# Later selections of the second token block, and value quads that start at dot 96 instead of 80

### What does this kernel compute?

```python
def peer_ffn(t, w_q, sub_keys, u_tab, v_tab):
    ...
    sv, si = lax.top_k(s, PEER_TOPK)
    cand_s = (sv[:, :, 0, :, None] + sv[:, :, 1, None, :]).reshape(...)
    cand_i = (si[:, :, 0, :, None] * PEER_N_KEYS + si[:, :, 1, None, :]).reshape(...)
    top_s, pos = lax.top_k(cand_s, PEER_TOPK)
    idx = jnp.take_along_axis(cand_i, pos, axis=-1)
    g = jax.nn.softmax(top_s, axis=-1)
    def expert_chunk(args):
        xc, ic, gc = args
        u = u_tab[ic]
        act = jax.nn.gelu(jnp.einsum('cd,chkd->chk', xc, u).astype(jnp.float32))
        w = (gc * act).astype(xc.dtype)
        return jnp.einsum('chk,chkd->cd', w, v_tab[ic])
```

### Which lines change?

The value quads start at dot 96 (`EARLY`), and `TAIL_QUAD` is 54 to match. Selections 8 to 15 move from dots 51, 58, ... 100 to dots 54, 65, 76, 87, 97, 104, 111 and 118, and the gate normalisations with them. Hot pairs, most index and weight transfers, and the last join come 16 dots later; a few transfers at the end are held at dots 250 to 255. ScalarE's exponentials and gelus are placed anew among the up chunks.

```diff
-EARLY = 5 * TOPK
-TAIL_QUAD = 58
+EARLY = 6 * TOPK
+TAIL_QUAD = 54
...
-INDEX_UP = {19: 0, 26: 1}
+INDEX_UP = {19: 0, 27: 1}
...
-SELECT_DOTS = {7 * w - 5: w for w in range(1, HEADS)}
-UP_EXP = {1: 4, 5: 5, 9: 6, 13: 7, 18: 8, 22: 9, 27: 10, 31: 11}
-UP_GELU = {3: 0, 11: 1, 20: 2, 28: 3}
-HOT_DOTS = tuple(106 + 3 * b for b in range(GB))
-LAST_JOIN_DOT = 155
+SELECT_DOTS = {(7 * w - 5 if w < PH else 54 + 11 * (w - PH) if w < 12 else 97 + 7 * (w - 12)): w for w in range(1, HEADS)}
+UP_EXP = {1: 4, 4: 5, 8: 6, 11: 7, 16: 8, 22: 9, 28: 10}
+UP_GELU = {3: 0, 9: 1, 17: 2, 25: 3}
+HOT_DOTS = tuple(122 + 3 * b for b in range(GB))
+LAST_JOIN_DOT = 171
...
-INDEX_OUT = {54 + 12 * w: w for w in range(HEADS)}
-INDEX_IN = {66 + 12 * w: w for w in range(HEADS)}
-NORM_DOTS = {max(8 * w - 2, w + 1): w for w in range(HEADS)}
-WEIGHTS_OUT = {max(18 + 16 * w, 68 + 12 * w): w for w in range(HEADS - 1)}
-WEIGHTS_IN = {max(21 + 16 * w, 78 + 12 * w): w for w in range(HEADS - 1)}
+INDEX_OUT = {(54, 68)[w] if w < 2 else 70 + 12 * w: w for w in range(HEADS)}
+INDEX_IN = {(66, 82)[w] if w < 2 else min(82 + 12 * w, 255): w for w in range(HEADS)}
+NORM_DOTS = {(max(8 * w - 2, w + 1) if w < PH else 60 + 11 * (w - PH) if w < 12 else 104 + 7 * (w - 12)): w for w in range(HEADS)}
+WEIGHTS_OUT = {max(18 + 16 * w, 84 + 12 * w): w for w in range(HEADS - 1)}
+WEIGHTS_IN = {min(94 + 12 * w, 254): w for w in range(HEADS - 1)}
...
-                if k == TAIL_QUAD:
+                if k == 4 * HEADS - 6:
                     row_weight(HEADS - 1)
...
             dots_gelu(4)
+            gate_exp(11)
             gate_exp(12)
+            dots_gelu(5)
             gate_exp(13)
-            dots_gelu(5)
             gate_exp(14)
+            dots_gelu(6)
             gate_exp(15)
-            for w in range(6, HEADS):
-                if w == 9:
+            for w in range(7, HEADS):
+                if w == 10:
                     for q in range(4):
                         gain_rows(q)
-                if w == 10:
+                if w == 11:
                     for q in range(4):
                         acc_out(q)
                 dots_gelu(w)
```

### Where does the old version spend its time?

One profiled execution on the slowest core, in us unless ns is written; L12 is line 12 of the kernel. 1 busy time (PEld: TensorE's weight loads), 2 busy tenths in 40 slices (PEclk: granted clock), 3 DMA queues, 4 the chain that ended last, 5 costly groups with the idle time before them and its releaser, 6 DMA issues.

```text
span 1717.5 us, 18722 instructions
## 1 busy us (share of the span) xinstructions
PE 1334.3 (78%) x6900; PEld 937.9 (55%) x6900; DVE 1195.2 (70%) x2071; ACT 191.7 (11%) x401; POOL 878.8 (51%) x603
## 2 busy tenths in 40 slices
PE   6878997999999999974347676667776667777766
PEld 4437786887888888861013343434443434445532
DVE  7869898876599999997768788864453444434442
ACT  2013664002111111120000000000000000000000
POOL 3401232332244544546678888875555556455652
PEclk8999998999999999996767676788998889889988
DMA  9998887899798889969899999999999999999997
GB/s 380 421 420 312 319 328 296 363 422 364 301 367 344 305 347 386 351 261 393 327 378 372 367 402 386 393 377 407 389 416 403 408 385 408 404 379 405 404 368 307
DMA packets 108084, 633.90 MB, mean 369 GB/s; under 512 B 29130, under 2 KB 29386, under 8 KB 32458
## 3 DMA queue, kind: packets, MB, share of 16 engines
q0 software_dynamic: 73728, 397.69, 58.5%
q1 hardware_dynamic: 34272, 235.09, 34.3%
HBM read 769.84 MB, written 2.10 MB: 449 GB/s over the span
## 4 chain that ended last, share of the span: by engine, by line
DMA 29%; PE 25%; DVE 17%; POOL 15%; issue 13%; ACT 1%; POOLq 0%; DVEq 0%; SPq 0%; ACTq 0%
DMA ada_ring<-in_peer_u,lru_sq 21%; PE ps L830 13%; PE ps L626 9%; DVE ada_ring L1257 6%; DMA ada_ring<-in_w_ada 5%; POOL ada_ring L567 5%; DVE ada_ring L1623 3%; POOL w_ring L589 3%; POOL hT L589 2%; POOL mixedT L589 2%; POOL keys_sb L589 2%; DMA ada_ring<-in_peer_v,sqsum 1%; POOL mixer L589 1%; DMA w_ring<-in_w_chunks 1%; PE ps L798 0%
## 5 line engine op out<-in xcount | busy, mean ns | idle before, releaser
L567 POOL DMA_INDIRECT ada_ring<-in_peer_u,lru_sq x230 | 385.0, 1674 | 362.6 <-DVE picks L1623 286.0
L1623 DVE CUSTOM_DVE_ANT_0 ada_ring<-ada_ring,first 128x2048 f32<-128x2048 f32 x128 | 290.1, 2290 | 308.1 <-DMA ada_ring<-in_peer_u,lru_sq 308.1
L927 PE MATMUL ps<-keys_sb,mixer 128*32 128x512 f32 x248 | 158.7, 801 | 158.7 <-DMA w_ring<-in_peer_v,sqsum 158.7
L1623 DVE CUSTOM_DVE_ANT_0 ada_ring<-ada_ring,silu_row 128x2048 f32<-128x2048 f32 x102 | 230.2, 2288 | 62.7 <-DMA ada_ring<-in_peer_u,lru_sq 62.7
L927 PE MATMUL ps<-hT,mixer 128*32 128x512 f32 x496 | 158.8, 799 | 145.3 <-DMA mixedT<-in_peer_v,sqsum 145.3
L1257 DVE CUSTOM_DVE_ANT_0 ada_ring<-ada_ring,silu_row 128x2048 f32<-128x2048 f32 x96 | 226.4, 2369 | 31.6 <-DMA ada_ring<-in_w_ada 30.6
L895 PE MATMUL ps<-mixer,w_ring 128*128 128x256 f32 x1024 | 229.4, 382 | 5.8 <-DVE x2T L1663 5.8
L895 PEld LDWEIGHTS ps<-mixer,w_ring 128*128 128x128 f32 x1024 | 192.0, 190 | 50.4 <-issue 18.0
L626 PE MATMUL ps<-hT,w_ring 128*128 128x256 f32 x960 | 214.8, 384 | 3.2 <-DMA w_ring<-in_w_chunks 2.4
L626 PEld LDWEIGHTS ps<-hT,w_ring 128*128 128x128 f32 x960 | 183.1, 193 | 30.2 <-DMA w_ring<-in_w_chunks 2.8
L927 PEld LDWEIGHTS ps<-hT,mixer 128*32 128x32 f32 x496 | 39.6, 141 | 244.6 <-issue 244.6
(11 more groups left out here) (262 smaller groups left out, 1697.8 us busy)
## 6 DMA issues: line engine op xcount, KB each, us to landing
ada_ring<-in_w_ada SPq DMA_DIRECT2D x96, 1024.0 KB, 9.0
w_ring<-in_dense SPq DMA_DIRECT2D x55, 1024.0 KB, 8.9
w_ring<-in_w_chunks SPq DMA_DIRECT2D x48, 1024.0 KB, 9.4
w_ring<-in_w_qkv SPq DMA_DIRECT2D x16, 640.0 KB, 11.1
mixer<-in_dense SPq DMA_DIRECT2D x9, 1024.0 KB, 9.1
ada_ring<-in_peer_u,lru_sq POOLq DMA_INDIRECT x230, 12.7
x2T<-in_xT SPq DMA_DIRECT2D x1, 2048.0 KB, 8.1
first<-in_gates SPq DMA_DIRECT2D x1, 1024.0 KB, 14.2
```

The source lines that it names most:

```text
L567: g.indirect_dma_start(u_rows[u_slot(n)], None, peer_u, bass.IndirectOffsetOnAxis(ap=u_idx[:, n:n + 1], axis=0), bounds_check=NKEY * NKEY ...
L927: last = mm(bank[ACC_BANKS[q]][g_ * GROUP:(g_ + 1) * GROUP, :], value_w[w % 2][:, at_:at_ + GROUP], v_rows[quad_set(k) * 4 + g_][:, q * 51 ...
L1623: v.tensor_tensor_reduce(u_rows[slot], u_rows[slot], h_token[t], 1.0, 0.0, ALU.mult, ALU.add, dots[t][:, m:m + 1]).then_inc(s_u_used, 1)
```

### How fast was the old version?

| what | before |
|---|---|
| median of three runs | 1725.51 us |
| the profiled execution, its time and its span | 1719.41 us, 1717.5 us |
| PE busy | 1334.3 us (78%) |
| DVE (VectorE) busy | 1195.2 us (70%) |
| POOL (GpSimd) busy | 878.8 us (51%) |
| DMA moved, mean rate | 633.90 MB, 369 GB/s |
| chain that ended last | DMA 29%, PE 25%, DVE 17%, POOL 15%, issue 13% |

### Did it help?

The edit cost 0.61% of the run time.

| | before | after |
|---|---|---|
| median time | 1727.62 us | 1739.32 us |
| runs, lowest to highest | 8, 1721.47 to 1733.69 us | 8, 1732.64 to 1742.11 us |
| ratio to before | | 1.0061, 95% interval 1.0038 to 1.0084 |
| the profiled execution's span | 1717.5 us | 1731.9 us |
| VectorE, GpSimd busy | 1195.2, 878.8 us | 1195.0, 881.9 us |

The account below looks back on a forecast made before the run. The prediction took the DMA engines as the bound, so only their idle time counts: 11 us gained in the up stage, less 2, 2 and 3, gives 4 us, from 1725.5 to about 1721; it predicted 1720 us, range 1708 to 1733.

Parts of the forecast that it names:

- a sum of 4 us gained: Whole kernel: 11 - 2 - 2 - 3 = 4 us gained, from 1725.5 to about 1721.
- the end: Last dots: dot 254 waits for the weight row after quad 54, third value slots for dot 255; 3 us lost.
- what bounds the kernel: Where the change acts, DMA engines run short, bytes stay; only DMA idle time removed or added counts.
- the gain in the up stage: By 760 us: dot 86 reached instead of 80, six more gathers, 4.6 MB, some 11 us at 400 GB/s.
- the dip at 740 to 760 us: DMA share 0.48: GpSimd queued dot 80's gather, then stands until the value gather at 760.38; dense up work must end first.
- the price of the late start: From 760 to 790 us: about 14 gathers moved, against about 15 worth of traffic before; 2 us back.
- four selections instead of three among the quads: Among the quads: four selections instead of three stall the four dot slots, GpSimd waiting about 11 us on VectorE; 2 us lost.
- TensorE's wait at up chunk 29: Up stage: TensorE's wait for weights leaving at dot 84 hides before 790 us.
- The strongest way to a slower kernel: VectorE and slots hold back 760 to 790 us and last dots twice as much, no more up-stage DMA; near 1735 us.

### Why was the prediction wrong?

It said 1720 us, from a sum of 4 us gained; the time was 1739.32 us, 11.7 us slower than before.

**The main cause** is that GpSimd's queue stands blocked behind VectorE, at two places. GpSimd queues all gathers in one fixed order, three dot gathers (one row of the first table for each token) and then the four of a value quad (rows of the second table), and dot n frees the slot of dot gather n + 4. While VectorE is at a selection (10.3 us), the next dot gather stands blocked, and all that stands behind it too. With quads from dot 96, a quad is queued after gathers 96, 99, 102, ..., 123. Selections after dots 97 and 118 block gathers 102 and 123, each the last ahead of a quad, so the quad can't be queued either, and the DMA share falls to 0.68 and 0.52. With these two selections one dot later the kernel took 1730.84 us instead of 1739.32. The second place is the end: dot 254 was followed by a wait of 24.66 us for weights that TensorE turned only behind quad 54, and the third set of value slots had to wait for dot 255. With those weights turned behind quad 52 as well, the kernel took 1724.25 us. The two together are 15.1 us, more than the whole loss.

**How much of it is new.** The kernel before had the first fault as well: one selection (after dot 93) stood as badly, with a share of 0.71, and one dot later that kernel took 1719.94 us, 7.2 us less. So the badly placed selections cost both kernels about the same, 7.2 us before and 8.5 after (by the ratios 0.0040 and 0.0038, each known to about 0.002 or 0.003). What then separates the two kernels is the end, 6.6 us, and the 4.3 us that are left with every selection well placed (1724.25 against 1719.94). The traces of one execution each put more on the selections, with 8.4 us more of idle DMA time from 820 to 940 us; the runs do not decide between the two accounts.

**Right: what bounds the kernel.** The prediction looked only for idle time of the DMA engines, at equal bytes. The bytes were equal, and the gains of the moved selections and of the earlier weights showed in the DMA share.

**Right: the gain in the up stage.** It counted six more gathers, 4.6 MB, by 760 us. By the rates of the 20 us stretches the kernel after was 3.6 MB ahead there. It had put dot 86 at 760 us; dot 84 began at 761.8.

**Wrong: how it read the dip at 740 to 760 us.** It took GpSimd to stand there until the dense up work let the first value gather go. GpSimd's waits were 11.16 and 8.85 us for VectorE, and only 2.33 us ahead of the value gather at 760.38. The first of them is for a selection. The second belongs to the switch from six dot slots to four: by the slot numbers of the kernel, gather 80 takes the slot of dot 78, whose work ended at 754.1 us, and it was queued at 755.02. With quads from dot 96 that wait is gone, since gather 96 takes the slot of dot 90. The wait for a selection stays (11.53 us in the changed kernel), so the share in this stretch rose from 0.48 to 0.65 only.

**Wrong, and the term that missed by most: the price of the late start, which it put at 2 us.** It took the dot gathers ahead of the first quad to move almost as much as quads do, 14 gathers from 760 to 790 us against 15 before. GpSimd queued nine in these 30 us, where the kernel before queued seven for dots and twelve for values: with dots alone the queue goes no faster than VectorE frees slots. The DMA engines moved 331 and 213 GB/s in 760 to 800 us, against 363 and 410 before, while VectorE was busy 39.2 of the 40 us and had a selection in them. The lead of 3.6 MB turned into a lag of 1.0 MB: 7.6 us by the shares, or some 11 us by the bytes at 400 GB/s, were given back. Part of that was regained by 900 us (lag 0.4 MB), where the kernel before had its own dip. With the selections left at their old dots and only the start late, the kernel took 1745.84 us.

**Wrong: four selections instead of three among the quads, which it put at 2 us.** It counted selections, and their place against the order of the queue decides: in the stretches with those after dots 104 and 111 the shares were 0.97 to 1.01, and with those after 97 and 118 they were 0.68 and 0.52. Moving these two by one dot was worth 8.5 us. What it read in the trace, a wait of GpSimd of about 11 us, was the right wait; whether a quad stands behind it was not asked.

**Right place, wrong size: the end.** It named dot 254 behind quad 54 and the third set of slots behind dot 255, and gave them 3 us. They cost 6.6 us when taken out last, 4.7 when taken out first.

**Right: TensorE's wait at up chunk 29.** It was forecast to hide. It was 19.33 us long, and with the first weights sent at dot 68 it vanished, while the first value gather stayed at 792.27 us (791.68 after) and the time at 1740.94 us.

**The strongest way to a slower kernel**, late start and late end at twice their size, near 1735 us, was the right family. It missed on the size of the late start, and it had no blocked quads in it.

What stays open: with every selection well placed, the kernel before takes 1719.94 us and the changed one 1724.25 us. Whether these 4 us are the late start alone wasn't tried. Nor was the new spacing with quads from dot 80, because the hot pairs, at dot 106 there, write over the scores that a selection at dot 111 or 118 still reads.

### What carries over to other kernels?

Where one engine queues two kinds of transfers in a fixed order, a long piece of work on the engine that frees the slots must not start when the transfer it blocks is the last ahead of the other kind; right after the other kind has been queued is a good place. Work it out modulo the period of the order, and do so again whenever the order's start moves. A long wait on a busy engine (19 us here) can be free, and one of 11 us on the engine that queues transfers can cost most of its length (7.2 us in the kernel before): look at the DMA share in the same 20 us before giving a wait a price. Work hung on the last few items of a list (dots 250 to 255 here) loses its slack all at once, so ask of each wait what still has to be queued behind it.

### What did the runs show of the hardware that was not expected?

The time GpSimd needs to queue one gather depends on what VectorE does. In the kernel after, the gather at 907.06 us, beside dots on VectorE, takes 1.91 us, and those from 909.28 to 914.46, while VectorE waits for its next row (908.1 to 915.1 us), take 0.99 us; beside the selection the one at 918.23 takes 0.98. From start to start it is 2.22 us (907.06 to 909.28), which is the pace of the dots themselves, against 1.29 us (909.28 to 910.57). Of the 67 dot gathers queued between 500 and 740 us, 52 take 1.9 to 2.5 us. That agrees in direction with the Trainium skill, SBUF — State Buffer, "Who interferes with whom", by which a VectorE instruction with two inputs in SBUF, as a dot has, contends with a GpSimd instruction that reads SBUF. No run here took this conflict away, so the traces show the longer time and not its reason.

In stretches where their share was 1.01 or 1.02 the DMA engines of the kernel after moved 396 to 423 GB/s, and 188 to 236 GB/s in the dips. So one lost stretch of 20 us at a share of 0.5 costs, by an estimate from these rates, about 4 MB, or 10 us.
